# Weights multiplied as plain float32, two k tiles side by side on TensorE, instead of in two float32r parts

## What was changed

No operand is split. The landed float32 chunk goes to TensorE as it is, and the stationary tiles are plain float32 too, with 64 columns for the own tokens. An even k tile multiplies on columns 0 to 63 of the array and adds into partitions 0 to 63 of the PSUM bank, an odd one on columns 64 to 127 into partitions 64 to 127; the shift and the addition of the two halves stay. `kv`, `ka` and `va` take one float32 product per tile and set of 128 tokens, on the whole array. The SBUF of `w_hi` goes to landing slots (13 instead of 9). The order of the weight stream changes at one place: the four units of `ka` and `va` alternate with the first four of the gates, and the attention steps move with them.

```diff
--- before.py
+++ after.py
@@ sizes and order of the weight stream
-RAW = 9
-SPLIT = 4
-AHEAD = 2
+RAW = 13
 X_LOADS = 3
-DVE_COLS = 1536
 TAIL = 3
-TAIL_DVE = 352
...
-    units = [(name, KT) for name in ("qb", "qa") for _ in range(2)]
-    units += [("kv", KT)]
-    units += [(name, KT) for name in ("ka", "va") for _ in range(2)]
-    units += [("gates", KT)] * (2 * FB)
+    units = [("qb", KT), ("qb", KT), ("qa", KT), ("qa", KT), ("kv", KT)]
+    for name in ("ka", "ka", "va", "va"):
+        units += [("gates", KT), (name, KT)]
+    units += [("gates", KT)] * FB
@@ buffers (some of them)
         raw = at("raw", 0, [P, RAW, SUBS * N])
-        w_lo = at("w_lo", 0, [P, RAW, SUBS * N], F32R)
-        w_hi = at("w_hi", 8 * RAW, [P, SPLIT, SUBS * N], F32R)
-        own_s = at("own_s", Z, [P, KT, 2, OWN], F32R)
-        win_s = at("win_s", Z + 8, [P, KT, 2, WIN], F32R)
+        own_s = at("own_s", Z, [P, KT, OWN])
+        win_s = at("win_s", Z + 8, [P, KT, WIN])
...
@@ GpSimd, ScalarE, VectorE: the splits of a chunk go
-                    pool.wait_ge(hi_ready, n + 1)
-                    nc.gpsimd.tensor_tensor(w_lo[:, slot, DVE_COLS:], raw[:, slot, DVE_COLS:],
-                                            w_hi[:, part, DVE_COLS:].bitcast(F32), ALU.subtract).then_inc(lo_pool, 1)
...
-                    act.wait_ge(raw_landed[slot], 16 * (LOADS.index(("w", n)) // RAW + 1))
-                    nc.scalar.copy(w_hi[:, n % SPLIT], raw[:, slot]).then_inc(hi_ready, 1)
...
-                    v.wait_ge(hi_ready, n + 1)
-                    nc.vector.tensor_tensor(w_lo[:, slot, 0:DVE_COLS], raw[:, slot, 0:DVE_COLS],
-                                            w_hi[:, part, 0:DVE_COLS].bitcast(F32), ALU.subtract).then_inc(lo_dve, 1)
...
@@ TensorE: the products
-            def products(c, part, tiles=range(SUBS)):
-
-                weights_part = (w_hi[:, c % SPLIT], w_lo[:, slot_of("w", c)])[part]
+                    pe.wait_ge(h_kept, FB + block)
+
+            def products(c, tiles=range(SUBS)):
                 for i in tiles:
                     u, k = TILES[SUBS * c + i]
-                    a, last = acc_of(u), k == UNITS[u][1] - 1
-                    moving = weights_part[:, i * N:(i + 1) * N]
-                    begins, ends = part == 0 and k == 0, part == 1 and last
+                    a, ends = acc_of(u), k >= UNITS[u][1] - 2
+                    moving = raw[:, slot_of("w", c), i * N:(i + 1) * N]
                     both = NAMES[u] == "kv"
-                    if begins and a + both >= ACCS:
-
+                    if k == 0 and a + both >= ACCS:
                         pe.wait_ge(acc_read, a + both - ACCS + 1)
                     if NAMES[u] in FULL:
-
                         for n, tile in enumerate((win_s, rest_s) if both else (win_s,)):
-                            out = bank[:, acc_bank(a + n)]
-                            if both and k == 0 and part == 0:
-                                pe.wait_ge(x_split, WIN_X + n + 1)
-                            ins = nc.tensor.matmul(out, tile[:, k, 0], moving, start=begins, stop=ends)
-                            if part == 0:
-                                nc.tensor.matmul(out, tile[:, k, 1], moving, start=False, stop=False)
+                            if both and k == 0:
+                                pe.wait_ge(x_scaled, WIN_X + n + 1)
+                            ins = nc.tensor.matmul(bank[:, acc_bank(a + n)], tile[:, k], moving, start=k == 0,
+                                                   stop=k == UNITS[u][1] - 1)
                         continue
-                    if part == 0:
-                        wait_operand(u, k)
-                    ins = nc.tensor.matmul(bank[:, acc_bank(a)], stationary[NAMES[u]][:, k].rearrange("p s t -> p (s t)"), moving,
-                                           start=begins, stop=ends)
+                    wait_operand(u, k)
+                    half = slice((k % 2) * OWN, (k % 2 + 1) * OWN)
+                    ins = nc.tensor.matmul(bank[half, acc_bank(a)], stationary[NAMES[u]][:, k], moving, start=k < 2, stop=ends)
                 return ins
             def stream_to(c):
                 while stream_next[0] <= c:
                     n = stream_next[0]
+                    stream_next[0] += 1
                     if n >= CHUNKS - TAIL:
                         for i in range(SUBS):
-                            pe.wait_ge(tail_high, tail_tile(n, i) + 1)
-                            products(n, 0, [i])
-                            pe.wait_ge(tail_dve, tail_tile(n, i) + 1)
-                            pe.wait_ge(tail_pool, tail_tile(n, i) + 1)
-                            last = products(n, 1, [i])
+                            pe.wait_ge(tail_landed[tail_tile(n, i)], 16)
+                            last = products(n, [i])
                         last.then_inc(chunk_used, 1)
-                        stream_next[0] += 1
                         continue
-
-                    pe.wait_ge(hi_ready, n + 1)
-                    products(n, 0)
-                    pe.wait_ge(lo_dve, n + 1)
-                    pe.wait_ge(lo_pool, n + 1)
-                    products(n, 1).then_inc(chunk_used, 1)
-                    stream_next[0] += 1
+                    pe.wait_ge(raw_landed[slot_of("w", n)], 16 * (LOADS.index(("w", n)) // RAW + 1))
+                    products(n).then_inc(chunk_used, 1)
...
@@ TensorE: the attention's own products stand at other points of the stream
-            stream_to(ENDS[first("va") + 1])
+            stream_to(ENDS[unit("gates", 0)])
...
+            stream_to(ENDS[unit("ka", 0)])
...
+            stream_to(ENDS[unit("gates", 2)] - 3)
...
@@ TensorE: the gains
-                    for part in range(2):
-                        ins = nc.tensor.matmul(bank[:, MISC + b], pick[:, nth * FB + b], rows_s[:, part], start=part == 0,
-                                               stop=part == 1)
-                    ins.then_inc(gains_out, 1)
+                    nc.tensor.matmul(bank[0:OWN, MISC + b], pick[:, nth * FB + b], rows[:], start=True,
+                                     stop=True).then_inc(gains_out, 1)
...
```

More of the change, by code:

```diff
@@ L100, with unit @@
 ENDS = [TILES.index((u, tiles - 1)) // SUBS for u, (_, tiles) in enumerate(UNITS)]
-def first(name):
-    return NAMES.index(name)
+def unit(name, i=0):
+    return [u for u, n in enumerate(NAMES) if n == name][i]
 FULL = ("kv", "ka", "va")
@@ L204, in build @@
         qb_sq = at("qb_sq", Z + 72, [OWN, NA_W])
[L207 to L214, removed]
+        pb = at("pb", Z + 4, [P, PAIRS, S])
+        qa_t = at("qa_t", Z + 16, [P, HEADS, OWN])
+        qb_t = at("qb_t", Z + 18, [P, HEADS, OWN])
+        kb_t = at("kb_t", Z + 20, [P, KV, S])
+        pa_t = at("pa_t", Z + 22, [P, HEADS, OWN])
+        ka_t = at("ka_t", Z + 24, [P, HEADS, WIN])
+        pb_t = at("pb_t", Z + 28, [P, PAIRS, 2, P])
+        pa = at("pa", Z + 80, [OWN, HEADS, WIN])
         ya_t = at("ya_t", Z + 24, [OWN, N])
@@ L332, in build @@
         loads = [(rope_kt[:], rope_k[:]), (rope_qt[:], rope_q[:]), (gqk[:], gains_qk[:]), (ident_t[:], ident[:]),
-                 (mask_raw[:], col_mask[:]), (p_raw[:], p_own[:]), (rows[:], gain_rows[:])]
+                 (mask_raw[:], col_mask[:]), (p_s[:], p_own[:]), (rows[:], gain_rows[:])]
         CONSTS = 16 * (len(loads) + ROWS * ROWS)
@@ L436, in fold_rows @@
                     half, folds = half // 2, folds + 1
[L438 to L443, removed]
+            for n in range(X_LOADS):
+                fold_rows(n)
             pool.wait_ge(consts_set, 2)
@@ L463, in root @@
                                         minus_half[0:OWN, 0:1], ALU.pow).then_inc(root_ready, 1)
[L465 to L472, removed]
+            for which in (MIX, PRE_FFN, FFN, EMB):
+                root(which)
             pool.wait_ge(y_scaled, 1)
@@ L527, in _, with gate_sum @@
[L527 to L535 removed]
+            def gate_sum(i):
+                move_down(unit("gates", i))
@@ new lines, in gate_opens @@
+            def gate_opens(i):
+                act.wait_ge(acc_read, acc_of(unit("gates", i)) + 1)
+                part = gates[:, i // FB, block_cols(i % FB)]
+                nc.scalar.activation(part, part, ACT.Sigmoid, scale=x_rstd[0:OWN, 0:1]).then_inc(gate_open, 1)
+            for n in range(X_LOADS):
+                take_input(n)
+            for u in (u_qb, u_qb + 1, u_qa, u_qa + 1):
+                move_down(u)
+            gate_sum(0)
+            act.wait_ge(kb_turned, 1)
+            nc.scalar.copy(kb_t[:].rearrange("p h s -> p (h s)"), bank[:, MISC]).then_inc(kb_kept, 1)
@@ L558, in _ @@
                                      accum_out=pb_sum[:, pr:pr + 1]).then_inc(pb_exped, 1)
-            after(ENDS[u_g + 1] + 2)
-            act.wait_ge(pa_step, 4)
-            nc.scalar.activation(pa[:], pa[:], ACT.Exp).then_inc(pa_exped, 1)
+            gate_sum(1)
             gate_sum(2)
-            for i in range(3):
```

(129 more changed lines are left out.)

294 lines of the change are left out of this document (71 added, 223 removed).

## The program it belongs to

```python
xn = rmsnorm(h, g_pre_mix)
proj = xn @ w_in                      # qa, ka, va, qb, kb, vb, gate_a, gate_b
ya = neighbourhood_attention(qa, ka, va, rpb) @ w_branch_a
yb = gqa_attention(qb, kb, vb) @ w_branch_b
mix = (jax.nn.sigmoid(gate_a) * ya + jax.nn.sigmoid(gate_b) * yb) @ w_out
h = h + rmsnorm(mix, g_post_mix)
gu = rmsnorm(h, g_pre_ffn) @ w_ffn_in
g, u = jnp.split(gu, 2, axis=-1)
h = h + rmsnorm((jax.nn.silu(g) * u) @ w_ffn_out, g_post_ffn)
e = p_l @ w_ple
h = h + rmsnorm(jax.nn.sigmoid(h @ w_ple_gate) * e, g_ple)
```

## Where the time went without the edit

| what | value |
|---|---|
| time, median of 3 runs | 902.95 us (901.44 to 903.09) |
| profiled execution, slowest core (core 6) | span 903.0 us |
| all cores in it | 895.7 to 903.0 us |
| TensorE matmuls busy | 673.5 us, 75% |
| VectorE busy | 688.4 us, 76% |
| ScalarE busy | 550.8 us, 61% |
| GpSimd busy | 731.2 us, 81% |
| DMA | 267.18 MB, mean 296 GB/s |

### Profiler output for the unedited kernel

One profiled execution on the slowest core, in us unless ns is written; L12 is line 12 of the kernel. 1 busy time (PEld: TensorE's weight loads), 2 busy tenths in 40 slices (PEclk: granted clock), 3 DMA queues, 4 the chain that ended last, 5 costly groups with the idle time before them and its releaser, 6 DMA issues.

```text
span 903.0 us, 6902 instructions; the slowest of 8 cores (895.7 to 903.0 us)
## 1 busy us (share of the span) xinstructions
PE 673.5 (75%) x2350; PEld 499.9 (55%) x2350; DVE 688.4 (76%) x461; ACT 550.8 (61%) x426; POOL 731.2 (81%) x287
## 2 busy tenths in 40 slices
PE   2464999996877578958776687776787798876783
PEld 1343887874654456636554465554565575554562
DVE  4869759698699879869557866667866799765995
ACT  5553445568588466659455775555765676665782
POOL 4898646487799879949889988889888999995795
PEclk9576788887999776868677877777777788887896
DMA  8998669999699988979899999999999999999971
GB/s 280 276 346 279 224 217 303 331 323 325 236 300 353 342 295 270 326 272 307 268 302 317 306 300 307 294 314 313 312 301 299 310 331 348 339 336 337 343 229 23
DMA packets 41289, 267.18 MB, mean 296 GB/s; under 512 B 6812, under 2 KB 7324, under 8 KB 9320
## 3 DMA queue, kind: packets, MB, share of 16 engines
q1 hardware_dynamic: 41176, 266.63, 90.1%
q10 hardware_dynamic: 80, 0.13, 0.1%
HBM read 266.22 MB, written 0.52 MB: 295 GB/s over the span
## 4 chain that ended last, share of the span: by engine, by line
POOL 41%; PE 21%; DVE 18%; ACT 9%; DMA 6%; issue 4%; SPq 0%; DVEq 0%; ACTq 0%
POOL w_lo L422 38%; PE bank L1116 13%; DVE w_lo L712 9%; ACT w_hi L495 8%; DMA raw<-weights 6%; PE bank L1110 5%; PE bank L1112 2%; POOL rest_sq L434 1%; POOL w_lo L418 1%; DVE ya_t L920 1%; DVE mix L926 1%; PE bank L1155 1%; DVE h L968 1%; DVE rest_g L722 0%; DVE yb_t L924 0%
## 5 line engine op out<-in xcount | busy, mean ns | idle before, releaser
L422 POOL TENSOR_TENSOR w_lo<-raw,w_hi 128x512 fp32r<-128x512 f32 x247 | 682.3, 2789 | 132.8 <-ACT w_hi L495 132.6
L712 DVE TENSOR_TENSOR w_lo<-raw,w_hi 128x1536 fp32r<-128x1536 f32 x247 | 525.5, 2159 | 89.5 <-ACT w_hi L495 89.0
L495 ACT CAST w_hi<-raw 128x2048 fp32r<-128x2048 f32 x247 | 460.6, 1903 | 85.6 <-PE bank L1110 34.0
L1116 PE MATMUL bank<-w_lo,h_s 128*128 128x512 f32 x416 | 146.1, 478 | 86.9 <-POOL w_lo L422 82.8
L1116 PEld LDWEIGHTS bank<-w_lo,h_s 128*128 128x128 f32 x416 | 92.5, 236 | 131.6 <-issue 114.7
L515 ACT COPY shift<-bank 64x512 f32<-64x512 f32 x58 | 33.7, 583 | 210.6 <-PE bank L1116 209.3
L1116 PE MATMUL bank<-w_hi,h_s 128*128 128x512 f32 x416 | 138.5, 459 | 1.2 <-issue 1.2
L1116 PEld LDWEIGHTS bank<-w_hi,h_s 128*128 128x128 f32 x416 | 94.7, 231 | 23.5 <-issue 1.9
L1116 PE MATMUL bank<-w_lo,own_s 128*128 128x512 f32 x192 | 65.3, 470 | 41.7 <-POOL w_lo L422 33.9
L1116 PE MATMUL bank<-w_hi,own_s 128*128 128x512 f32 x192 | 64.8, 469 | 26.0 <-ACT w_hi L495 26.0
L1116 PEld LDWEIGHTS bank<-w_lo,own_s 128*128 128x128 f32 x192 | 41.5, 229 | 62.0 <-issue 45.2
(11 more groups left out here) (184 smaller groups left out, 552.0 us busy)
## 6 DMA issues: line engine op xcount, KB each, us to landing
raw<-weights SPq DMA_DIRECT2D x247, 1024.0 KB, 10.0
raw<-weights SPq DMA_DIRECT2D x12, 256.0 KB, 8.4
raw<-x_win SPq DMA_DIRECT2D x1, 1024.0 KB, 13.6
raw<-x_rest SPq DMA_DIRECT2D x1, 1024.0 KB, 18.5
raw<-x_own SPq DMA_DIRECT2D x1, 512.0 KB, 5.1
h<-x_tok SPq DMA_DIRECT2D x1, 512.0 KB, 12.6
rope_kt<-rope_k SPq DMA_DIRECT2D x1, 256.0 KB
bias<-rpb SPq DMA_DIRECT2D x16, 16.0 KB
```

The lines of the kernel that those rows point to most:

```text
L422: nc.gpsimd.tensor_tensor(w_lo[:, slot, DVE_COLS:], raw[:, slot, DVE_COLS:], w_hi[:, part, DVE_COLS:].bitcast(F32), ALU.subtract).then_inc ...
L495: nc.scalar.copy(w_hi[:, n % SPLIT], raw[:, slot]).then_inc(hi_ready, 1)
L712: nc.vector.tensor_tensor(w_lo[:, slot, 0:DVE_COLS], raw[:, slot, 0:DVE_COLS], w_hi[:, part, 0:DVE_COLS].bitcast(F32), ALU.subtract).then_ ...
L1116: ins = nc.tensor.matmul(bank[:, acc_bank(a)], stationary[NAMES[u]][:, k].rearrange("p s t -> p (s t)"), moving, start=begins, stop=ends)
```

## Expected

The splits, led by GpSimd's remainder, and nearly saturated DMA were taken to bound the kernel before by turns. Afterwards 790 us of stream, 5 of start and 23 of tail make 818, plus 6 for holes: 824 us, range 798 to 950.

## Measured

New time over old: 0.9164, so faster.

The changed kernel takes 827.74 us (median of 4 runs, 824.82 to 828.0), against 903.02 us for the kernel before on the same chip. The ratio is 0.9164, with a 95% interval of 0.9144 to 0.9184: 8.4% faster.

What follows compares the result with a forecast made beforehand.

Steps and rivals of the forecast that it cites:

- 5 us of start: Start of the changed kernel, before the weight stream runs full: some 5 us on top of 790 us of stream.
- 23 us of tail: End of the changed kernel: a tail like the kernel before's, 23 us with almost no DMA.
- 6 us of holes: Places where the 13 landing slots do not cover the kv products or the norms: 6 us.
- the stream's own term: Weight stream of the changed kernel: 267 MB at about 338 GB/s, 790 us.
- The step that failed: TensorE's float32 products: 520 ns per 512-column record, 1.04 us a pair of tiles, 480 us for 460 pairs.
- The other side: Outcome slower than the kernel before, through TensorE's column halves not overlapping; slower was given 0.23.
- The rival: TensorE's column halves do not overlap: about 1090 us, or 960 us with a rising clock; chance a quarter.

## Afterwards

### Why the prediction was right

**What bounded the kernel before.** It was said that the split of the weights carried the chain, with GpSimd's remainder in front, while DMA was not quite full at a mean of 296 GB/s. That is shown, and it is the main cause of the measured gain. With nothing but the remainder taken out of the kernel before, and the number of products, the rounding, the 9 slots and the order left alone, it fell from 906.2 to 821.8 us in its one execution; with only GpSimd's 512 columns of each 2048 taken out it fell from 906.1 to 828.7 us, a ratio of 0.916, while VectorE went on with its 1536. The change itself brought 903.0 to 827.7 us, also 0.916. So the whole gain is what the removal of GpSimd's link gives, and then the weight stream ends the kernel.

**How GpSimd could be the link.** Its mean of 2.79 us a chunk is below the 3.1 us in which the stream brings one (1.05 MB at 337 GB/s), so the mean does not explain it. The chain does (start us, us, what):

```profile
663.34 19.82 POOL w_lo L422 x5
...
683.29 4.88 PE bank L1116 x12
...
688.19 0.02 ACT shift L515
...
688.68 1.91 ACT w_hi L495
```

The next such round starts at 690.66 us. From 427 to 702 us the rounds follow one another every 27.3 to 27.9 us, one for 8 chunks, which the stream could bring in 24.9 us. In each of them one of GpSimd's eight subtractions takes 8.7 us:

```profile
674.44 8.71 POOL L422 TENSOR_TENSOR w_lo<-raw,w_hi 128x512 fp32r<-128x512 f32 x1
674.95 5.08 DVE L712 TENSOR_TENSOR w_lo<-raw,w_hi 128x1536 fp32r<-128x1536 f32 x3
```

TensorE waits 5.7 us for that one and then runs the products that it held up. ScalarE's next instruction is the copy (`shift`) of the sum that these products finish, so its rounding of the next chunk waits too, and GpSimd then stands idle for 3.8 us until that rounding is there. Without GpSimd's part the stream ran full, at 339 GB/s, with ScalarE's copy where it was. Whether an earlier place for ScalarE's copy would have done as well was not tried.

**That the stream ends the changed kernel.** It was forecast as 790 us of stream (267 MB at 338 GB/s), 5 us of start, 23 us of tail and 6 us of holes (places where the landing slots do not cover a stop of TensorE), 824 us. Measured by the windows: between 60 and 800 us the core moved 267.1 - 16.3 - 2.9 = 247.9 MB in 740 us, 335 GB/s (16.3 MB are 60 us at 272 GB/s, 2.9 MB 27 us at 108). All 267.1 MB at that rate are 797 us. The first 60 us, at 272 GB/s, lost 11 us against it; the last 26 us lost 17. There are no holes to speak of, with a DMA share of 0.98 to 1.00 from 60 to 800 us. The sum is 797 + 11 + 17 = 825 us beside a span of 826.1; it is a division of the measured span and had to come out near it. The start was put 6 us too low and the stream 7, the holes and the tail 12 too high. That the total was met within 4 us of the measured 827.7 is in part luck, as these offset each other. Two stretches of the 740 us, 150 to 250 and 760 to 800 us, ran at 327 and 326 GB/s instead of 337; counted as holes they are 4 us, and the stream's own term is that much smaller. With half the products left out the kernel still took 812.7 us, at a clock of 0.52, about the lower of TensorE's two levels, and with all of them and nine slots, on the same chip, 814.5 and 818.3 us, so TensorE's work stands behind the stream.

**What the float32 products cost.** The profile shows a float32 product as two records. The forecast took 520 ns for one record of 512 columns, from float32 records of the attention at a granted clock of 0.81 (the share of TensorE's 2.4 GHz that it is given), and so 1.04 us for a pair of tiles. That they are dearer than float32r products was right, the size not: with a clock of 1.00 the records are 0.43 us apart, 16 tiles in pairs take 7.02 us (0.88 us a pair), and 16 whole-array products 13.93 us. The step that failed is that the clock of the kernel before was carried over. Its mean was 0.77 to 0.83 on the eight cores, and in the changed kernel it is 0.96 to 0.97 on all. The waits of the kernel before (us in total, times, longest):

```profile
PE bank L1116 <- POOL w_lo L422: 148.2, 127, 8.7
```

And a stretch of the changed kernel:

```profile
454.07 1.94 PE L856 MATMUL bank<-raw,h_s 128*64 128x512 f32 x8 [0.82 <-DMA raw<-weights]
455.94 0.46 PE L885 MATMUL bank<-ident_t,hid_t 64*128 64x64 f32 x4
457.81 1.94 PE L856 MATMUL bank<-raw,h_s 128*64 128x512 f32 x8 [1.42 <-DMA raw<-weights]
```

TensorE's long waits for GpSimd became short ones for each chunk, 0.8 to 1.4 us. After a long one the clock was low: 0.58 from 656 to 661 us, behind a wait of 5.7 us. With the float32r products kept and only the remainder, or only GpSimd's part, taken out, the profiled cores had means of 0.90 to 0.96, so the clock rises without any float32 product. The waits are not the whole reason, though: from 176 to 202 us, where the price was read, TensorE of the kernel before was busy for 24.7 of 26 us and still had 0.81. What set that value stays open; the changed kernel with nine slots had it too, on all cores for some 160 us of one execution. The miss cost the forecast nothing, as TensorE does not set the end.

**That an even and an odd tile run side by side.** No row of the kernel before could show this, and it was given three chances in four. The trace of the changed kernel shows it: the same 32 records take 7.02 us alternating between the halves and 13.93 us on the whole array, a factor of 1.98. The Trainium skill, "TensorEngine Tiling (Array Packing)", section "Key Properties", says that tiles run independently and can load weights and multiply in parallel; the trace agrees.

**The other side.** The rival was a slower kernel if the halves did not overlap: 1057 us of TensorE at the old clock, about 1090 us in all, or some 960 us if the clock rose. With every product put on one half the kernel took 963.4 us, 6% slower than before. So the change pays only because of the overlap: the removed remainder makes room for it, and the overlap keeps the dearer products inside that room. How much overlap is needed is less than full. With the halves used in turn, 8 tiles each, 32 tiles took 22.6 us, under the 24.6 us of their stream, and cores with a clock of 0.98 took about 830 us. Full overlap buys room for a lower clock: at 0.81 the kernel with the halves in turn let the stream fall to 306 GB/s on one core, and two cores took 857 and 859 us, while the changed kernel with nine slots held 342 GB/s at 0.81.

**The slots and the stream's order.** The forecast counted on the 13 slots only to cover kv, ka and va. With 9 slots the kernel took 814.5 and 818.3 us, and 829.3 and 830.5 us in two executions in which two cores had a lower clock. Against the 906.2 us of the kernel before on that chip none of these is a loss. The new order of ka, va and the gates was not tried by itself; as the DMA share is 1.00 in that stretch with 9 slots too, nothing shows that it is needed, nor that it is not.

### What to carry to other kernels

Find which link keeps a nearly full stream from being full before pricing the rest: here one engine's quarter of a split cost 77 us, while the weight queue was at 90% of the span. Do not clear an engine by its mean: GpSimd's 2.79 us a chunk was below the stream's 3.1, and what held the kernel in the middle of its span was one subtraction in eight that took 8.7 us, with all that waited behind it. A change that removes the link may make another engine's work dearer, as long as that engine's time for a chunk stays under the chunk's stream time; price it in us per chunk (here 1.8 against 3.1), at more than one clock, as the new pattern may be granted another one than the old. Where the price rests on two operations overlapping, put both on the same resource once to learn what the overlap is worth.

### What the runs showed of the hardware

- Float32 products of 64 stationary columns gained a factor of 1.98 from alternating between column halves: 439 ns a tile against 870 ns for a product on the whole array. On one half alone a tile took 0.86 us, so a narrow product by itself is no cheaper than a wide one.
- When eight products of one half were followed by eight of the other, TensorE overlapped part of them by itself: 32 tiles in 22.6 us, where 32 x 0.86 = 27.5 us were expected. That the later half starts ahead of the last records of the earlier one is inferred from the density of the records, which carry no half.
- VectorE's and GpSimd's subtractions disturb each other. VectorE's, of 1536 columns, took 1735 to 3941 ns beside GpSimd's and 1741 to 2219 ns without them; its mean fell from 2159 to 1758 ns. GpSimd's 512 columns took between 1265 and 8719 ns. The one of 8.7 us shown above ran beside four subtractions of VectorE, 1.74 us each, that followed closely on one another; it ended 1.1 us after the last of them, and the next one, with VectorE idle, took 1.27 us. The Trainium skill, "SBUF — State Buffer", section "SBUF: two separate sides", says that the two engines hold a shared port pair as an exclusive lock, and that a VectorE operation with two SBUF inputs takes it against a GpSimd one that reads SBUF. The spread of both agrees with that; no run here shows the lock itself.
- With half of its products, in bursts of about 2 us and pauses of 0.5 to 1.7 us, TensorE was granted a clock of 0.52, and with all of them, at the same busy share, 1.00. All eight cores working with almost no pause on one column half kept 0.98 in four of five executions; in the fifth the four cores of one die had 0.89 to 0.90.
